# The last stage of a hybrid encoder layer as seven half-size products per phase

## The chip, the core and the metric

The kernel runs on one core of a Trainium2 chip. The metric is the device time of one execution in microseconds (us), the median of three runs; the profile shows one execution, and its span runs from the first to the last instruction. Five engines work beside each other: TensorE (PE) multiplies, with its weight load in a queue of its own (PEld), VectorE (DVE) and ScalarE (ACT) work on tiles in SBUF and PSUM, GpSimd (POOL) on tiles in SBUF, and SyncE (SP) here only issues transfers. They wait for each other by semaphores. TensorE's clock has two levels, 1.2 and 2.4 GHz; the profile gives the granted share of the higher one.

## The reference, cut to what matters

One encoder layer over 1536 tokens (1024 and 512) of width 1024. Two branches, an mLSTM and an attention, give two arrays of width 1024, each already multiplied by its gate path. The last stage multiplies each by its weights, gates the results, adds them, multiplies by a third matrix, adds the input and normalises the rows:

```python
    y_m = (h_mem * jax.nn.sigmoid(o_m.astype(f32)) * jax.nn.silu(z_m.astype(f32))).astype(x.dtype) @ w_mo
...
    y_a = (att * jax.nn.silu(z_a.astype(f32))).astype(x.dtype) @ w_ao

    merged = jax.nn.sigmoid(g_m) * y_m + jax.nn.sigmoid(g_a) * y_a
    return x + merged @ w_out
...
    y_prompt = _rmsnorm(xp, norm_final)
    y_sample = _rmsnorm(xs, norm_final)
```

All is float32. So each of the three products is 1024 by 1024 weights with 1024 by 1536 activations.

## The kernel before

The kernel has four stages, one after the other, each in a `Scope` that takes its semaphores and buffers, has a barrier at its start, and gives them back at its end: `project` (input products), `attend`, `mlstm`, and `finish`, the last one, which alone is changed. The branches' results lie in DRAM as `g_mem` and `g_att`, features by tokens, and the sigmoids of the gates in `p_feat`.

A float32 product is made of three in a faster format. Every operand is split into a high part, a rounded copy (ScalarE, `ACT.Copy` into a tile of type fp32r), and a low part, the operand less the high part (a subtraction on GpSimd, for the very first pieces on VectorE). `product` (L101 to L109) adds up high by high, low by high and high by low in one bank of PSUM, over the 8 parts of 128 of the contraction.

`finish` has three phases. In the first two, `w_mo` with `g_mem` and then `w_ao` with `g_att`, the output is feature-major: blocks of 128 features by 512 tokens, order `firsts`, 24 blocks a phase, 24 matmuls of 512 columns each. VectorE multiplies each full bank by its gate, loaded into `stage` (L2132, L2139). The first phase's blocks go to DRAM as `part`; in the second they come back in `add`, are added (L2142), and the sums in `stage` are split at once as activations of the third phase, `w_out`. Its output is token-major, 128 tokens by 512 features, order `seconds`: VectorE adds the input `x` (L2156), ScalarE squares and sums the row (L2117), the root and its reciprocal follow, and VectorE scales the row by it and by `norm_final` (L2167). SP stores it.

Whole operands in high and low parts stay in SBUF: `act_hi`, `act_lo` for all 1536 tokens and `w_hi`, `w_lo` for two units of 512 columns. Six banks of PSUM (`NB`) are in use. The order of SP's transfers is that of `finish_plan` (L1903), a list by hand, sorted by ticks, one tick per block; the order of the splits is `splits`. Each engine works through its own list in order, and an instruction that waits holds up all that stands behind it on its engine.

The first stage, `project`, already computes its products by the same seven-product scheme, with GpSimd and VectorE making sums and low parts (L623, L753 to L769) and VectorE adding from PSUM (L794).

Of the kernel before, what the change touches and what calls it, by code (L numbers as in the profile page):

```python
# [4 lines left out]
F32 = mybir.dt.float32  # L5
F32R = mybir.dt.float32r
ALU = mybir.AluOpType
# [1889 lines left out]
QBUFS = 3  # L1897
PHASES = 3
PER_PHASE = CB * 2 * NCH
QS = 2 * NCH  # L1900


def finish_plan():  # L1903

    plan = []

    def at(tick, kind, *n):
        plan.append((tick, len(plan), kind, n))

    at(-5.0, "weights", 0, 0)  # L1910
    at(-4.9, "rows", 0, 0, 0)
    at(-4.8, "rows", 0, 0, 1)
    at(-4.7, "weights", 0, 1)
    at(-4.6, "rows", 0, 0, 2)
    at(-4.5, "rows", 0, 0, 3)
    at(-4.4, "weights", 1, 0)
    at(-1.0, "gate", 0)
    at(-0.5, "weights", 1, 1)
    at(0.0, "gate", 1)
    at(0.5, "gate", 2)  # L1920
    for i in range(ACT_PCS):
        at(1.0 + i, "rows", 0, 1, i)
        at(5.0 + i, "rows", 0, 2, i)
        at(9.0 + i // 2, "rows", 1, 0, i)
        at(13.0 + 2.1 * (i // 2), "rows", 1, 1, i)
        at(18.5 + 10.0 * (i // 2), "rows", 1, 2, i)
    for phase in (1, 2):
        end = PER_PHASE * phase
        for h, tick in enumerate((-10.0, -2.9)):
            at(end + tick, "weights", 2 * phase, h)  # L1930
        for h, tick in enumerate((-1.8, 1.2)):
            at(end + tick, "weights", 2 * phase + 1, h)
    for q in range(2 * QS):
        if q < QS:
            at(4 * q + 4.9, "store part", q)
        if q >= QBUFS:
            late = 0.0 if q < QS + QBUFS else 3.6
            at(4 * (q - QBUFS) + 6.2 + late, "gate", q)
    for m in range(PER_PHASE):
        at(PER_PHASE + m - 1.3, "add", m)  # L1940
    plan.sort()
    return plan


def finish(nc, x, p_feat, g_mem, g_att, w_mo, w_ao, w_out, norm_final, part, y):
# [6 lines left out]
    with Scope(nc, "f") as sc:  # L1952
        act_hi = sc.sb("act_hi", [P, KT, T], F32R)
        act_lo = sc.sb("act_lo", [P, KT, T], F32R)
        w_hi = sc.sb("w_hi", [P, 2, KT, UNIT], F32R)
        w_lo = sc.sb("w_lo", [P, 2, KT, UNIT], F32R)
        raw = sc.sb("raw", [P, KT // 2, UNIT])
        act_raw = [sc.sb(f"act_raw{b}", [P, 2, CH]) for b in range(2)]
        add = sc.sb("add", [P, 2, CH])
        stage = sc.sb("stage", [P, QBUFS, 4, CH])  # L1960
        stat = sc.sb("stat", [P, 2, 4])
        acc = [sc.pb(f"acc{b}", [P, CH]) for b in range(NB)]

        xt = [a[:].rearrange("p a b -> p (a b)") for a in act_raw]
        yt = [stage[:, 0, 2 * b:2 * b + 2, :].rearrange("p a b -> p (a b)") for b in range(2)]
        gain = add[:].rearrange("p a b -> p (a b)")

        raw_loaded = sc.sem("raw_loaded")
        w_hi_made, w_lo_made = sc.sem("w_hi_made"), sc.sem("w_lo_made")
        act_loaded = sc.sems("act_loaded", 2)  # L1970
        act_hi_made = sc.sem("act_hi_made")
        act_lo_made = sc.sems("act_lo_made", 2)
        acc_full = sc.sem("acc_full")
        evacuated = sc.sems("evacuated", NB)
        gate_loaded, part_stored = sc.sems("gate_loaded", QBUFS), sc.sems("part_stored", QBUFS)
        add_loaded, gated = sc.sems("add_loaded", 2), sc.sem("gated")
# [279 lines left out]
```

## Time and profile before

| | |
|---|---|
| median of 3 runs | 2481.69 us (2481.43 to 2484.13) |
| profiled execution: span (its own time is the span and what lies around it; the median stands 2.3 us above) | 2479.4 us |
| TensorE busy, whole span | 2293.3 us, 92% |
| VectorE, ScalarE, GpSimd busy | 1598.3, 1221.5, 1143.1 us |
| last stage, first to last start of a matmul | 2069.0 to 2471.4 us |
| mean granted clock of TensorE | 0.975 |

A page of the profile gives the busy time of each engine, then the chain of work that ended last. A timeline row has start, duration, engine, line, operation and tiles; "x4" means four such operations merged into one row, and a bracket holds the idle time before it and what ended it. A tile name stands for all buffers of that name; the first letter is the stage (a, t, m, f). L106 to L108 are the three matmuls of `product`.

### The profile page before, as it was taken

The page shows a single profiled execution, that of the slowest core. Times are in us where ns is not written, and L with a number is a line of the kernel's source. Part 1 is how long each engine was busy: PE and PEld are TensorE (multiplying, and loading weights), DVE is VectorE, ACT ScalarE, POOL GpSimd, SP SyncE. Part 2 cuts the span into 40 slices and gives each one's busy share as a digit, 9 for nine tenths or more (in the row PEclk, how much of TensorE's full clock was granted, in tenths as well). Part 3 has the DMA queues.
Part 4 walks back from the last instruction along what each step waited for, and adds up shares of the span by engine and source line. Part 5 has one row for each costly group of instructions (what it writes and reads, how often), then busy time and mean ns, then how long its engine had stood idle before and what let it go on. Part 6 is the DMA issues. An engine that isn't in the chain of part 4 may idle for free. (4 is left out here: it accounts for less than half of the span.)

```text
span 2479.4 us, 38165 instructions
## 1 busy us (share of the span) xinstructions
PE 2293.3 (92%) x14261; PEld 2105.2 (85%) x14261; DVE 1598.3 (64%) x2159; ACT 1221.5 (49%) x1956; POOL 1143.1 (46%) x626
## 2 busy tenths in 40 slices
PE   5999999999999999999969998989689995999998
PEld 5999999999999999999957777777578884888887
DVE  5566786767657667776548887888588872113222
ACT  4234653455533564345437887878578762220121
POOL 1455555545345545655437777777400003443420
PEclk9999999999999999999989999999899997999999
DMA  3334444465634444444352322321245525663332
GB/s 129 120 117 150 132 156 150 140 215 180 223 120 137 138 133 148 151 155 159 115 178 86 94 92 82 94 71 33 61 149 165 160 78 186 221 208 99 126 120 85
DMA packets 203457, 331.88 MB, mean 134 GB/s; under 512 B 10288, under 2 KB 96144, under 8 KB 203280
## 3 DMA queue, kind: packets, MB, share of 16 engines
q1 hardware_dynamic: 177712, 275.57, 34.2%
q10 hardware_dynamic: 25568, 54.01, 5.8%
q8 instruction: 104, 1.70, 0.3%
q14 instruction: 73, 0.60, 0.1%
HBM read 223.18 MB, written 106.37 MB: 133 GB/s over the span
## 5 line engine op out<-in xcount | busy, mean ns | idle before, releaser
L623 POOL TENSOR_TENSOR a_w_lo<-a_raw,a_w_hi 128x1024 fp32r<-128x1024 f32 (+1 forms) x152 | 394.3, 2595 | 321.6 <-ACT a_w_hi L960 321.4
L1082 PE MATMUL a_acc<-a_w_hi,a_act_hi 128*128 128x256 f32 (+1 forms) x1512 | 435.1, 288 | 11.2 <-DVE a_stage L794 8.5
L1083 PE MATMUL a_acc<-a_w_lo,a_act_hi 128*128 128x256 f32 (+1 forms) x1512 | 430.6, 285 | 0.0
L1084 PE MATMUL a_acc<-a_w_hi,a_act_lo 128*128 128x256 f32 (+1 forms) x1512 | 430.5, 285 | 0.0
L1082 PE MATMUL a_acc<-a_act_hi,a_w_hi 128*128 128x384 f32 x1120 | 381.7, 341 | 16.4 <-DVE a_stage L794 12.1
L1084 PE MATMUL a_acc<-a_act_hi,a_w_lo 128*128 128x384 f32 x1120 | 376.0, 336 | 0.0
L1083 PE MATMUL a_acc<-a_act_lo,a_w_hi 128*128 128x384 f32 x1120 | 375.8, 336 | 0.0
L1783 POOL TENSOR_TENSOR t_prob<-t_prob,t_rsum 128x1024 f32<-128x1024 f32 (+1 forms) x192 | 308.2, 1609 | 126.0 <-DVE t_rsum L1803 126.0
L960 ACT ACTIVATE a_w_hi<-a_raw 128x1024 fp32r<-128x1024 f32 (+1 forms) x190 | 201.4, 1060 | 330.8 <-PE a_acc L1084 324.0
L1082 PEld LDWEIGHTS a_acc<-a_w_hi,a_act_hi 128*128 128x128 f32 x1512 | 292.3, 193 | 13.1 <-issue 9.6
L1083 PEld LDWEIGHTS a_acc<-a_w_lo,a_act_hi 128*128 128x128 f32 x1512 | 292.2, 193 | 0.0
L1084 PEld LDWEIGHTS a_acc<-a_w_hi,a_act_lo 128*128 128x128 f32 x1512 | 292.1, 193 | 0.0
L794 DVE TENSOR_TENSOR a_stage<-a_parts,a_acc 128x768 f32<-128x768 f32 (+2 forms) x152 | 144.2, 948 | 164.1 <-PE a_acc L1084 163.8
L1082 PEld LDWEIGHTS a_acc<-a_act_hi,a_w_hi 128*128 128x128 f32 x1120 | 211.4, 189 | 20.8 <-issue 15.9
L2086 POOL TENSOR_TENSOR f_w_lo<-f_raw,f_w_hi 128x512 fp32r<-128x512 f32 x48 | 63.7, 1357 | 354.1 <-ACT f_w_hi L2102 354.1
L1799 DVE TENSOR_REDUCE t_nmax<-t_scr 128x1 f32<-128x1024 f32 (+1 forms) x192 | 199.4, 1039 | 35.7 <-PE t_scr L1862 35.5
L1809 DVE TENSOR_TENSOR t_pt_lo<-t_flip,t_pt_hi 128x512 fp32r<-128x512 f32 x320 | 206.9, 680 | 18.3 <-issue 10.3
L1862 PE MATMUL t_scr<-t_k,t_q 128*128 128x512 f32 x640 | 185.8, 406 | 29.7 <-DMA t_k<-stacks 19.5
L1830 ACT ACTIVATE t_prob<-t_scr,t_nmax 128x1024 f32<-128x1024 f32 (+1 forms) x192 | 187.5, 977 | 49.1 <-DVE t_nmax L1799 33.5
L1083 PEld LDWEIGHTS a_acc<-a_act_lo,a_w_hi 128*128 128x128 f32 x1120 | 211.5, 189 | 0.0
L1084 PEld LDWEIGHTS a_acc<-a_act_hi,a_w_lo 128*128 128x128 f32 x1120 | 211.2, 189 | 0.0
L1871 PE MATMUL t_flip<-t_ident,t_prob 128*128 128x128 f32 x1280 | 183.6, 277 | 25.5 <-DVE t_pt_lo L1809 25.3
(217 smaller groups left out, 5045.5 us busy)
## 6 DMA issues: line engine op xcount, KB each, us to landing
a_raw<-w_in SPq DMA_DIRECT2D x56, 1024.0 KB, 5.3
p_feat<-a_stage ACTq DMA_DIRECT2D x40, 768.0 KB, 4.3
stacks<-a_guest SPq DMA_DIRECT2D x72, 256.0 KB, 2.7
a_raw<-w_in SPq DMA_DIRECT2D x32, 512.0 KB, 4.7
p_tok<-a_stage ACTq DMA_DIRECT2D x20, 768.0 KB, 3.6
t_q<-stacks SPq DMA_DIRECT2D x8, 1536.0 KB, 6.5
t_k<-stacks SPq DMA_DIRECT2D x16, 768.0 KB, 8.9
m_raw<-p_feat SPq DMA_DIRECT2D x24, 512.0 KB, 4.0
```

Of the source, the lines that this page charges most:

```text
L623: nc.gpsimd.tensor_sub(slot_of(w_lo, r, b), weights_of(r, b), slot_of(w_hi, r, b).bitcast(F32))\
L794: ins = nc.vector.tensor_add(out, known[:, :, skip:], a[:, :, skip:])
L960: nc.scalar.activation(slot_of(w_hi, r, b), weights_of(r, b), ACT.Copy).then_inc(hi_made, 1)
L1082: nc.tensor.matmul(out, s_hi, m_hi, start=begin, stop=False)
L1083: nc.tensor.matmul(out, s_hi, m_lo, start=False, stop=False)
L1084: last = nc.tensor.matmul(out, s_lo, m_hi, start=False, stop=end)
L1783: nc.gpsimd.tensor_mul(prob[n % 3][:, 0:w], prob[n % 3][:, 0:w], rsum[:, 1, n % 4:n % 4 + 1].to_broadcast([P, w])).then_inc(normed, 1)
L1799: nc.vector.tensor_reduce(out=nmax[:, n % 4:n % 4 + 1], in_=scr[n % 2][:, 0:w], axis=AX.X, op=ALU.max, negate=True).then_inc(max_made, 1)
L1809: nc.vector.tensor_sub(pt_lo[b][place(m, i)], flip[x % FLIPS][:], pt_hi[b][place(m, i)].bitcast(F32)).then_inc(lo_made[x % FLIPS], 1)
L1830: nc.scalar.activation(prob[n % 3][:, 0:w], scr[n % 2][:, 0:w], ACT.Exp, bias=nmax[:, n % 4:n % 4 + 1], accum_out=rsum[:, 0, n % 4:n % 4 + ...
L1862: ins = nc.tensor.matmul(scr[n % 2][:, i * CH:(i + 1) * CH], q_t[s][:, hd % 2, q * P:(q + 1) * P], k_t[s][:, part, keys], start=(part == 0 ...
L1871: ins = nc.tensor.transpose(flip[x % FLIPS][:, j, :], prob[n % 3][:, (4 * i + j) * P:(4 * i + j + 1) * P], ident[:])
```

## The change

The three products of `finish` are computed by Strassen's scheme in Winograd's form. Each operand is cut into four parts: activations `a11` to `a22` (halves of the tokens, 768 each, by halves of the contraction, 512), weights `b11` to `b22` (halves of the contraction by halves of the features). Seven products of half size, `F11`, `F12`, `F7`, `F6`, `F5`, `F3`, `F4`, take the place of eight. Four of them need sums of activation parts ("a sum", VectorE) and four need sums of weight parts ("b sum", GpSimd), made in place in the raw buffers. Every product's operands are split just ahead of it: high parts on ScalarE, "a low" on VectorE (128 by 768), "b low" on GpSimd (128 by 512), into two sets of buffers by turns, four pieces each.

The results are combined in two buffers, `first` and `second`: F11 is copied out of PSUM by ScalarE, the others are added to the buffers by VectorE ("evacuate": one addition for F12, F7, F3, F4 and two for F6, F5). When a quarter of the output is complete (after F12, F5, F3, F4), GpSimd multiplies it by its gate, in 4 tiles of 128 by 768. In the first phase, now `w_ao` with `g_att`, it is stored to `part`; in the second, `w_mo` with `g_mem`, `part` is loaded and VectorE adds it ("merge"). Three quarters of the merged result are written straight into the raw places of the third phase's operands, the fourth goes by DRAM. In the third phase, GpSimd adds `x` ("add rows", "add x", pieces of 128 by 512) to the partial sums, and the rows are squared, scaled and stored in halves of 512.

`finish_plan` now orders all engines, one tick per product. The matmuls of the first two phases have 384 columns, two to a tile of 768 tokens; those of the third have 512. PSUM holds one product at a time in four tiles of two banks. The first loads come in four pieces, and the first product runs over them piece by piece. The scope has 57 semaphores, 35 before. The diff, cut:

```diff
@@ -1894,51 +1894,109 @@
...
-QBUFS = 3
-PHASES = 3
-PER_PHASE = CB * 2 * NCH
-QS = 2 * NCH
+HT2 = T // 2
+HB = CH
+KB = KT // 2
+MT, ROWT = HB // P, HT2 // P
+PRODS = 7
+NPHASE = 3
+F11, F12, F7, F6, F5, F3, F4 = range(PRODS)
+BLOCKS = (F12, F5, F3, F4)
+EVACUATIONS = (0, 1, 1, 2, 2, 1, 1)
+A_ROLE = {F11: "a11", F12: "a12", F7: "a21", F6: "a21", F5: "a11", F3: "a21", F4: "a22"}
+B_ROLE = {F11: "b11", F12: "b21", F7: "b12", F6: "b12", F5: "b11", F3: "b22", F4: "b12"}
+A_SUMS, B_SUMS = (F7, F6, F5, F3), (F7, F6, F5, F4)
+A_PLACES = ({"a11": 0, "a12": 1, "a21": 2, "a22": 3},) * 2 + ({"a11": 3, "a12": 1, "a21": 2, "a22": 0},)
+B_PLACES = {"b11": 0, "b12": 1, "b21": 2, "b22": 3}
+A_PART = {"a11": (0, 0), "a12": (0, 1), "a21": (1, 0), "a22": (1, 1)}
+B_PART = {"b11": (0, 0), "b12": (0, 1), "b21": (1, 0), "b22": (1, 1)}
+NTILE, GATES = 7, 4
+OUTS = ((0, 0), (1, 1), (0, 1), (1, 0))
...
+    plan = {e: [] for e in ("sp", "pool", "act", "dve", "pe")}
...
+    for phase in range(NPHASE):
+        base = PRODS * phase
+        count = tiles_of(phase)
+        last = phase == NPHASE - 1
+        for j in range(PRODS):
+            g = base + j
+            for k in range(KB):
+                ready = g - (0.6 if g == PRODS * 2 else 0.93) + 0.1 * k
+                at("act", ready, "b high", g, k)
+                at("act", ready + 0.01, "a high", g, k)
+                at("pool", ready + 0.06, "b low", g, k)
+                at("dve", ready + 0.06, "a low", g, k)
+                if j in A_SUMS:
+                    at("dve", g - 1.38 + 0.09 * k, "a sum", g, k)
+                if j in B_SUMS:
+                    at("pool", g - 1.45 + 0.09 * k, "b sum", g, k)
+            for m in range(count):
+                done = g + (m + 1) / count
+                at("pe", g + m / count, "product", g, m)
+                if j == F11:
+                    at("act", done + 0.02, "copy", phase, m)
+                else:
+                    at("dve", done + 0.02, "evacuate", g, m)
+                if j == F12 and last:
+                    at("pool", done + 0.3, "add rows", m)
+                if j in BLOCKS and not last:
+                    n = BLOCKS.index(j) * MT + m
+                    late = 0.08
+                    at("pool", done + late, "gate", phase, n)
+                    if phase == 0:
+                        at("sp", done + 0.25, "store part", n)
+                    else:
+                        at("dve", done + 0.2, "merge", n)
+                        if j == BLOCKS[0]:
+                            at("sp", done + 0.3, "store merged", n)
+        if not last:
+            for n in range(len(BLOCKS) * MT):
+                use = base + BLOCKS[n // MT] + (n % MT + 1) / MT
+                at("sp", use - 0.75 if phase else use - 0.9, "load gate", phase, n)
+                if phase:
+                    at("sp", use - 0.5, "load part", n)
+    at("sp", -3.0, "load first")
+    for i, (what, role) in enumerate((("a", "a12"), ("b", "b21"), ("a", "a21"), ("b", "b12"), ("b", "b22"), ("a", "a22"))):
+        at("sp", -2.0 + 0.1 * i, f"load {what}", 0, role)
...
+        end = PRODS * phase
+        for tick, what, role in ((-1.6, "b", "b11"), (-1.5, "a", "a11"), (-1.45, "a", "a12"), (-1.3, "b", "b21"),
+                                 (-0.9, "a", "a21"), (-0.85, "b", "b22"), (0.02, "b", "b12"), (0.05, "a", "a22")):
+            if what == "b" or phase == 1:
+                at("sp", end + tick, f"load {what}", phase, role)
+    at("sp", PRODS * 2 - 1.35, "load merged")
+    base = PRODS * 2
+    at("sp", base + 0.6, "load rows")
+    for n in range(3 * ROWT):
+        if n < ROWT:
+            use = base + F6 + (n + 1) / ROWT + 0.15
+        else:
+            use = base + F5 + ((n - ROWT) // 2 + 1) / ROWT + 0.2 + 0.05 * (n % 2)
+        at("sp", use - 0.9, "load x", n)
+        at("pool", use, "add x", n)
...
     with Scope(nc, "f") as sc:
...
+        plan = finish_plan()
+        a_raw = [sc.sb(f"a_raw{i}", [P, KB, HT2]) for i in range(4)]
+        b_raw = [sc.sb(f"b_raw{i}", [P, KB, HB]) for i in range(4)]
+        a_hi = [sc.sb(f"a_hi{i}", [P, KB, HT2], F32R) for i in range(2)]
+        a_lo = [sc.sb(f"a_lo{i}", [P, KB, HT2], F32R) for i in range(2)]
+        b_hi = [sc.sb(f"b_hi{i}", [P, KB, HB], F32R) for i in range(2)]
+        b_lo = [sc.sb(f"b_lo{i}", [P, KB, HB], F32R) for i in range(2)]
+        first, second = sc.sb("first", [P, MT * HT2]), sc.sb("second", [P, MT * HT2])
+        tile = sc.sb("tile", [P, NTILE * HT2])
+        stat = sc.sb("stat", [P, TT, 5])
+        acc = [sc.pb(f"acc{i}", [P, 2, CH]) for i in range(MT)]
...
+                for _, _, kind, n in plan["sp"]:
+                    if kind == "load first":
+                        for k in range(KB):
+                            sp.dma_start(b_raw[0][:, k, :], b_source(0, "b11")[:, k, :]).then_inc(b_head[k], 16)
+                            sp.dma_start(a_raw[0][:, k, :], a_source(0, "a11")[:, k, :]).then_inc(a_head[k], 16)
+                    elif kind == "load a":
+                        phase, role = n
+                        old = PRODS * (phase - 1)
+                        if phase:
+                            if role == "a11":
+                                sp.wait_ge(gated, gates_made(0, 2 * MT - 1))
...
+                        s = a_place(phase, role)
+                        sp.dma_start(a_raw[s][:], a_source(phase, role)).then_inc(a_loaded[s], 16)
...
+                    elif kind == "load gate":
...
+                        else:
+                            sp.wait_ge(merged, CREDIT + i - GATES + 1)
+                        t, f = OUTS[i // MT]
+                        row = gate_row[phase] + f * HB + i % MT * P
+                        sp.dma_start(cut(s), p_feat[row:row + P, t * HT2:(t + 1) * HT2]).then_inc(gate_loaded[s], 16)
...
+                for _, _, kind, n in plan["pool"]:
+                    if kind == "b sum":
...
+                        b = {role: b_raw[s][:, k, :] for role, s in B_PLACES.items()}
+                        if j == F7:
+                            await_b(pool, g, k, "b22")
+                            await_b(pool, g, k, "b12")
+                            ins = nc.gpsimd.tensor_sub(b["b12"], b["b22"], b["b12"])
...
+                        ins.then_inc(b_summed, 1)
+                    elif kind == "b low":
+                        g, k = n
+                        pool.wait_ge(b_hi_made, splits_made(g, k))
+                        nc.gpsimd.tensor_sub(b_lo[g % 2][:, k, :], b_rawk(g, k), b_hi[g % 2][:, k, :].bitcast(F32)).then_inc(b_lo_made, 1)
+                    elif kind == "gate":
...
+                        pool.wait_ge(gate_loaded[s], gate_loads(phase, i))
+                        pool.wait_ge(evacuated, evacuations(PRODS * phase + j, m))
+                        src = {F12: piece(second, 0, m), F5: a_raw[a_place(0, "a11")][:, m, :],
+                               F3: piece(first, 0, m), F4: piece(second, 0, m)}[j]
+                        nc.gpsimd.tensor_mul(cut(s), cut(s), src).then_inc(gated, 1)
...
+                    elif kind == "add x":
...
+                        pool.wait_ge(x_loaded[i % 3], CREDIT + 16 * (i // 3 + 1))
+                        pool.wait_ge(evacuated, count)
+                        where = piece(buffer, 2, t % ROWT)
+                        nc.gpsimd.tensor_add(where, where, x_cut[i % 3]).then_inc(x_added, 1)
...
+                for _, _, kind, n in plan["act"]:
+                    if kind == "b high":
...
+                        if g >= 2:
+                            act.wait_ge(multiplied, tiles_done(g - 2, tiles_of((g - 2) // PRODS) - 1))
+                        nc.scalar.activation(b_hi[g % 2][:, k, :], b_rawk(g, k), ACT.Copy).then_inc(b_hi_made, 1)
...
+                for _, _, kind, n in plan["dve"]:
+                    if kind == "a sum":
...
+                        if j == F7:
+                            await_a(g, k, "a11")
+                            await_a(g, k, "a21")
+                            ins = nc.vector.tensor_sub(a["a21"], a["a11"], a["a21"])
...
+                        ins.then_inc(a_summed, 1)
+                    elif kind == "a low":
+                        g, k = n
+                        dve.wait_ge(a_hi_made, splits_made(g, k))
+                        nc.vector.tensor_sub(a_lo[g % 2][:, k, :], a_rawk(g, k), a_hi[g % 2][:, k, :].bitcast(F32)).then_inc(a_lo_made, 1)
+                    elif kind == "evacuate":
+                        g, m = n
+                        phase, j = divmod(g, PRODS)
+                        dve.wait_ge(multiplied, tiles_done(g, m))
...
+                        if j == F12:
+                            dve.wait_ge(copied, copies_made(phase, m))
+                            if phase:
+                                dve.wait_ge(gated, gates_made(phase - 1, 3 * MT + old_tile(phase, m)))
+                            nc.vector.tensor_add(two, one, bank(phase, m)).then_inc(evacuated, 1)
...
+                        elif j == F6:
+                            dve.wait_ge(evacuated, evacuations(g - 1, m))
+                            nc.vector.tensor_add(two, two, bank(phase, m)).then_inc(evacuated, 1)
+                            nc.vector.tensor_add(one, one, bank(phase, m)).then_inc(evacuated, 1)
...
+                    elif kind == "merge":
...
+                        dve.wait_ge(part_loaded[part_slot(i) - GATES], CREDIT + 16 * (i // (NTILE - GATES) + 1))
+                        dve.wait_ge(gated, gates_made(1, i))
...
+                            out = cut(s)
+                        else:
+                            role = {1: "a22", 2: "a12", 3: "a21"}[i // MT]
+                            out = a_raw[a_place(2, role)][:, m, :]
+                        nc.vector.tensor_add(out, cut(s), cut(part_slot(i))).then_inc(merged, 1)
...
+                def await_operands(g, k):
+                    pe.wait_ge(a_lo_made, splits_made(g, k))
+                    pe.wait_ge(b_lo_made, splits_made(g, k))
...
+                for k in range(KB):
+                    await_operands(0, k)
+                    for m in range(MT):
+                        for h in range(2):
+                            ins = feature_step(0, m, k, h)
...
+                for _, _, kind, n in plan["pe"]:
+                    g, m = n
...
+                    await_bank(g, m)
+                    for k in range(KB):
+                        if m == 0:
+                            await_operands(g, k)
+                        if phase < 2:
+                            for h in range(2):
+                                ins = feature_step(g, m, k, h)
+                        else:
+                            b, o = g % 2, slice(m * P, (m + 1) * P)
+                            ins = triple(bank(phase, m), a_hi[b][:, k, o], a_lo[b][:, k, o], b_hi[b][:, k, :], b_lo[b][:, k, :],
...
+                    ins.then_inc(multiplied, 1)
```

## Rows read from the trace of the kernel before

**Rows 1.** Windows: us, busy us of each engine, clock, DMA share, GB/s.
```profile
2070.00:2080.00 10.00, 4.35 (x11) 2.96 (x9) 2.55 (x2) 4.08 (x6) 3.92 (x5) 0.67 0.59 210
...
2220.00:2230.00 10.00, 10.00 (x45) 8.27 (x45) 2.98 (x4) 3.74 (x6) 3.03 (x3) 1.00 0.95 345
...
2280.00:2300.00 20.00, 20.00 (x90) 16.57 (x89) 5.52 (x8) 2.17 (x3) 1.03 (x1) 1.00 0.40 144
```
**Rows 2.** By tile, f_acc: duration ns min/median/max, first and last start.
```profile
L106 PE MATMUL f_acc<-f_act_hi,f_w_hi x384: 389/389/764, 2069.0 to 2340.4; 128*128 128x512 f32 x192
...
L108 PE MATMUL f_acc<-f_w_hi,f_act_lo x192: 388/389/389, 2341.5 to 2471.4; 128*128 128x512 f32 x192
```
**Rows 3.** Timeline of TensorE, 512 columns, then 384: start, duration, what.
```profile
2087.45 0.39 PE L106 MATMUL f_acc<-f_act_hi,f_w_hi 128*128 128x512 f32 x1
...
2090.85 0.39 PE L106 MATMUL f_acc<-f_act_hi,f_w_hi 128*128 128x512 f32 x1
...
1150.09 0.33 PE L1083 MATMUL a_acc<-a_act_lo,a_w_hi 128*128 128x384 f32 x1
...
1155.99 0.33 PE L1084 MATMUL a_acc<-a_act_hi,a_w_lo 128*128 128x384 f32 x1
```
**Rows 4.** Timelines of VectorE and GpSimd, 2210 to 2345 us.
```profile
2227.12 0.69 DVE L2139 TENSOR_TENSOR f_stage<-f_stage,f_acc 128x512 f32<-128x512 f32 x1 [3.96 <-PE f_acc L108]
...
2255.11 0.69 DVE L2142 TENSOR_TENSOR f_stage<-f_stage,f_add 128x512 f32<-128x512 f32 x1
...
2260.55 2.78 DVE L2142 TENSOR_TENSOR f_stage<-f_stage,f_add 128x512 f32<-128x512 f32 x1
...
2211.57 5.05 POOL L2086 TENSOR_TENSOR f_w_lo<-f_raw,f_w_hi 128x512 fp32r<-128x512 f32 x4 [5.95 <-ACT f_w_hi L2102]
...
2226.97 5.50 POOL L2086 TENSOR_TENSOR f_w_lo<-f_raw,f_w_hi 128x512 fp32r<-128x512 f32 x4 [10.36 <-ACT f_w_hi L2102]
...
2255.45 10.14 POOL L2091 TENSOR_TENSOR f_act_lo<-f_stage,f_act_hi 128x1024 fp32r<-128x1024 f32 x4 [9.88 <-ACT f_act_hi L2112]
```
**Rows 5.** The same two timelines, 100 to 150 us (first stage).
```profile
104.12 1.22 DVE L759 TENSOR_TENSOR a_rest<-a_rest,a_raw 128x1024 f32<-128x1024 f32 x1
...
104.16 3.44 POOL L623 TENSOR_TENSOR a_w_lo<-a_raw,a_w_hi 128x1024 fp32r<-128x1024 f32 x1 [1.91 <-ACT a_w_hi L960]
```
**Rows 6.** By tile, durations ns: f_add, f_raw, f_act_raw, a_acc.
```profile
L2142 DVE TENSOR_TENSOR f_stage<-f_stage,f_add x24: 691/693/2782, 2217.0 to 2342.1; 128x512 f32<-128x512 f32 x24
...
L2102 ACT ACTIVATE f_w_hi<-f_raw x48: 612/616/633, 2063.4 to 2356.6; 128x512 fp32r<-128x512 f32 x48
...
L2086 POOL TENSOR_TENSOR f_w_lo<-f_raw,f_w_hi x48: 1261/1292/2257, 2064.1 to 2359.4; 128x512 fp32r<-128x512 f32 x48
...
L2091 POOL TENSOR_TENSOR f_act_lo<-f_act_raw,f_act_hi x20: 2380/2396/2837, 2107.4 to 2243.2; 128x1024 fp32r<-128x1024 f32 x20
...
L794 DVE TENSOR_TENSOR a_stage<-a_parts,a_acc x152: 917/949/980, 50.1 to 1254.7; 128x768 f32<-128x768 f32 x144, 128x744 f32<-128x744 f32 x4, 128x792 f32<-128x792 f32 x4
```
**Rows 7.** Timeline of the last stage's head, in brackets idle time before.
```profile
2058.22 0.37 SPq L2026 DMA_DIRECT2D f_raw<-w_mo  x1
...
2069.02 0.76 PE L106 MATMUL f_acc<-f_act_hi,f_w_hi 128*128 128x512 f32 x1 [18.27 <-DVE f_act_lo L2125]
...
2081.03 0.76 PE L106 MATMUL f_acc<-f_act_hi,f_w_hi 128*128 128x512 f32 x1 [6.68 <-DVE f_act_lo L2125]
```
**Rows 8.** SP's queue, waits: total us, times, longest.
```profile
SPq L2015 <- PEq L2015: 2.9, 1, 2.9
```
**Rows 9.** DMA issues by line: KB each, median us to landing.
```profile
f_add<-part SPq DMA_DIRECT2D x24, 256.0 KB, 2.6
```
**Rows 10.** Timelines of the last stage's end: VectorE, ScalarE, SP's queue.
```profile
2471.85 0.69 DVE L2156 TENSOR_TENSOR f_stage<-f_act_raw,f_acc 128x512 f32<-128x512 f32 x1 [4.66 <-PE f_acc L108]
...
2472.61 1.06 ACT L2117 ACTIVATE f_act_raw<-f_stage 128x1024 f32<-128x1024 f32 x1 [9.31 <-DVEq L2160]
...
2475.73 0.34 SPq L2076 DMA_DIRECT2D y<-f_stage  x1
```

More of the change, by code:

```diff
@@ L1952, in finish @@
     with Scope(nc, "f") as sc:
[L1953 to L1973, printed above, removed]
@@ new lines, in gates_made, with old_tile, gate_slot, gate_loads @@
+        def gates_made(phase, n):
+            return CREDIT + phase * len(BLOCKS) * MT + n + 1
+        def old_tile(phase, m):
+            return ((m + 1) * CH - 1) // HT2 if phase == NPHASE - 1 else m
+        def gate_slot(phase, n):
+            return n % NTILE if phase == 0 else n % GATES
+        def gate_loads(phase, n):
+            s = gate_slot(phase, n)
+            before = sum(q % NTILE == s for q in range(len(BLOCKS) * MT)) if phase else 0
+            return CREDIT + 16 * (before + (n // GATES if phase else n // NTILE) + 1)
@@ new lines, in stores_of, with cut, part_slot, piece @@
+        def stores_of(slot):
+            return CREDIT + 16 * sum(q % NTILE == slot for q in range(len(BLOCKS) * MT))
+        def cut(s):
+            return tile[:, s * HT2:(s + 1) * HT2]
+        def part_slot(n):
+            return GATES + n % (NTILE - GATES)
+        def piece(buffer, phase, m):
+            n = HT2 if phase < NPHASE - 1 else CH
+            return buffer[:, m * n:(m + 1) * n]
+        def halves(ap, phase):
+            return ap.rearrange("p (h t) -> p h t", h=2) if phase < NPHASE - 1 else ap
@@ new lines, in bank, with out_piece @@
+        def bank(phase, m):
+            return acc[m][:, :, 0:HT2 // 2] if phase < NPHASE - 1 else acc[m // 2][:, m % 2, :]
+        def out_piece(t, h):
+            half, m = divmod(t, ROWT)
+            if half == 0:
+                return piece(tile if h == 0 else first, 2, m)
+            return piece(second, 2, m) if h == 0 else piece(y22, 2, m)
+        y22 = a_raw[a_place(2, "a11")][:].rearrange("p a b -> p (a b)")
+        spare = a_raw[a_place(2, "a12")][:].rearrange("p a b -> p (a b)")
@@ L2015, in finish, with x_piece @@
+        gain, junk = spare[:, 0:D], [spare[:, D + CH * h:D + CH * (h + 1)] for h in range(2)]
+        x_cut = [tile[:, (GATES + i) * HT2:(GATES + i) * HT2 + CH] for i in range(3)]
+        def x_piece(n):
+            if n < ROWT:
+                return n, 1, first, evacuations(2 * PRODS + F6, n)
+            m, other = divmod(n - ROWT, 2)
+            return ROWT + m, 0 if other else 1, second if other else y22, evacuations(2 * PRODS + F5, m)
         nc.all_engine_barrier()
```

528 lines of the change are left out of this document (302 added, 226 removed).

## Prediction

> **What bounds the kernel now.** I read the windows of the last stage first [rows 1]: from 2084 us on, TensorE is busy all of each window at clock 1.00, while VectorE and GpSimd are busy for a third of it or less. The instructions by tile give its ends [rows 2]: first matmul at 2069.0, last one started at 2471.4, 1728 in all. The timeline gives the step [rows 3]: 15 matmuls of 512 columns take 3.40 us, 0.2267 each, so 1728 take 391.7 us; the other 10.7 us of the 402.4 lie in the head. So the last stage is bound by TensorE alone, and fewer columns would shorten it, if nothing else becomes the bound. The reader should look next at what the two helper engines do when both work [rows 4, 5], since the change gives them several times the work.
>
> **TensorE's term.** Seven products of half size replace eight. In the first two phases a product is 4 tiles x 4 k x 2 halves x 3 = 96 matmuls of 384 columns, in the third 6 x 4 x 3 = 72 of 512. 384 columns stood in the first stage: 34 steps in 5.90 us, 0.1735 each [rows 3]. So 2 x 672 x 0.1735 = 233.2, and 504 x 0.2267 = 114.3, together 347.5 us: 44.2 less than 391.7. A product is 16.7 us (16.3 in the third phase).
>
> **The port's term.** VectorE subtracting or adding two SBUF operands and GpSimd doing the same never run together. At 2260.55 a VectorE add that takes 0.69 alone takes 2.78, ending 0.7 after the third of GpSimd's four subtractions, and those four take 10.14 in place of 4 x 2.40: VectorE held them up by 0.54 [rows 4, 6]. At 104.16 GpSimd's 2.40 became 3.44, by 1.04, next to a VectorE operation of 1024 [rows 5]. So they take turns at something that I call the port, and their times add up: VectorE 0.54 for 512 elements, 1.04 for 1024, and midway 0.79 for 768 (an estimate); GpSimd 1.26 for 512 (5.05/4) [rows 4], 2.40 for 1024 [rows 6], midway 1.83 for 768. VectorE with one operand in PSUM is not held up: 0.69 at 2227.12 amid four GpSimd subtractions [rows 4], and 152 of 768 lie within 917 to 980 ns [rows 6].
>
> A phase of the changed stage puts on that port:
> - VectorE: 28 "a low" and 16 "a sum" of 768: 44 x 0.79 = 34.8 us.
> - GpSimd: 28 "b low" and 16 "b sum" of 512: 44 x 1.26 = 55.4.
> - First and second phase: 16 gates of 768 on GpSimd, 29.3. Second: 16 merges on VectorE, 12.6. Third: 6 "add rows" and 18 "add x" of 512 on GpSimd, 30.2.
>
> That is 119.5, 132.1 and 120.4, in sum 372.0 us, more than TensorE's 347.5. So the bound moves from TensorE to the port, and most of the 44 us saved is lost there. Both engines work through their lists in order, so a gate or merge listed ahead of the next product's splits delays these, and TensorE behind them. The worst places, port work against TensorE's time of one product: F6 of the second phase, behind the sums (8.2), three gates (5.5) and four merges (3.2), with its own splits 8.2: 25.1 against 16.7; F6 of the third, 24 against 16.3; F4 of the third, behind "b sum" (5.0) and ten "add x" (12.6): 25.8 against 16.3. Splits can't run further ahead: ScalarE's "high" waits for the product two before.
>
> A rule of the Trainium skill bears on the gates, as no row above shows a VectorE operation beside a GpSimd multiplication. SBUF — State Buffer, section Who interferes with whom: a VectorE operation with two SBUF inputs and a GpSimd operation that reads SBUF block each other wholly, whatever they compute. The rows agree for subtractions, with the 2.78 us above. By the rule the sum is the 372.0; were the multiplications exempt, the 32 gates (58.6) would fall out, 313.4, and TensorE's 347.5 would be the bound, which is the first rival.
>
> **Other parts.** PSUM additions are 32 x 0.95 = 30.4 us a phase on VectorE [rows 6] (third: 48 x 0.69 = 33), off the port, so I cost them at nothing: GpSimd, with 85 us a phase, is to use the port meanwhile. If that cover is gone, they cost up to 94 us (second rival). ScalarE has 8 copies per product, 4 x 0.62 [rows 6] and 4 of 768 at about 0.85 (estimate between 0.62 and 1.06 [rows 6, 10]), 6 us of 16.7: nothing. Loads: some 24.6 MB in the second phase in 132 us is 186 GB/s, against 345 reached [rows 1].
>
> **Head.** The scope takes 57 semaphores in place of 35; SP waited 2.9 us at the barrier behind the old ones [rows 8], 0.083 each, so first load 1.8 later than 2058.2 [rows 7], at 2060.0 (bounds 0 and 3 us later). Now 256 KB, landing in 2.6 [rows 9], starts the work in place of 1 MB: b11's first piece split by ScalarE (0.62), the port starts at 2063.4 and the first matmul stands near 2066, 3 us sooner than now; the 6.7 us gap at 2074 [rows 7] goes too. But F7's sums need seven operands, 8.9 MB: 25.8 us at 345 GB/s, 27 with the landing, so 2087. Until then the port has 16.4 us of splits in 23.6: 7.2 idle.
>
> **Sum.** 2063.4 + 372.0 + 7.2 + 5 = 2447.6 for the last split. The 5 is for other idle time of the port (three "add x" buffers reloaded in 2.6 + 0.4 us [rows 9, 10] against 1.26 of work, POOL at a gate whose tile isn't evacuated), between 0 and the 94 above; I take it near 0, as GpSimd has the longer list and arrives late, when its inputs are there. The last product may start 2.0 before the last split (pieces come every 2.05, its first tile uses 0.68 each) and takes 16.3: 2461.9. Behind it, now 7.8 us from 2471.6 to 2479.4 [rows 2, 10]; Square on half a row saves 0.4: 7.4, so 2469.3. The span now is 2479.4: 10.1 us less. The profiled execution's span stands 2.3 below the median of the runs, 2481.7, which I keep: **2471.6 us, 0.4% faster.** About 0.2%, 5 us, is what a measurement can tell from no change.
>
> **Rivals.**
> - *The port does not outlast TensorE* (multiplications exempt, or GpSimd faster in new shapes). Then 2066 + 347.5 + some 2.5 at the half clock of the start [rows 1, 7] + 7.4 = 2423, so 2426. Against it: every pair of rows that I found. 6%.
> - *GpSimd stands at the head of its list while VectorE adds from PSUM* (slower). Gates and "add x" wait for "evacuate", which lies in VectorE's list behind splits that wait for the port; then neither uses it. Price: the uncovered share of 94 us. From (10.1 + 5)/94 = 16% beyond the forecast it is slower by over 0.2%; at 30% +28, 2500. For it: after F6 and F5 VectorE has two additions per tile, and merges wait for gates in turn. Against it: VectorE's own list is the shorter. 24%.
> - *Loads late at the two changes of phase.* SP issues in order; "load a" of the second phase waits for F5's gates, those for the port, with every load behind it in SP's queue waiting too; 1.57 MB is 4.6 us at 345 GB/s. Some 5 us at each change: 2482, no change. 16%.
>
> **Chances.** The forecast as worked out, 2457 (no idle beyond the head, less 10 us of error in the prices) to 2477: 54%. So faster 54 + 6 = 60%, same 16%, slower 24%. For 8 in 10 the range runs from 2452 to 2500: the first rival lies outside below, and of the second its worst part above. The likeliest case alone is 2457 to 2477.
>
> **What would show it.** Right: in the middle of the phases GpSimd is busy for over 90% of a window, TensorE for 85 to 95%, waiting for "a low" or "b low"; VectorE's subtractions average well above 0.9 us, its PSUM additions 0.95; 384 columns step by 0.1735; TensorE's longest waits lie before F6 and F4. Wrong: TensorE at 99% (first rival), GpSimd idle behind "evacuate" or behind loads (the others), or the clock at half level over many products because of these waits, which I priced at nothing since a product that waits for the port has the time.

## The result and the profile after

The changed kernel takes 2504.96 us (2504.11 to 2505.6, 4 runs) against 2481.56 (2480.61 to 2484.13, 4 runs): ratio 1.0095, 95% interval 1.0081 to 1.0109. It is slower, 33.4 us above the forecast and outside its range. The profiled execution has a span of 2503.8 us at clock 0.963.

Windows of the last stage answer to [rows 1]: us, busy us of TensorE, weight loads, VectorE, ScalarE and GpSimd, clock, DMA share, GB/s.

```profile
2120.00:2130.00 10.00, 7.88 (x34) 7.15 (x35) 7.06 (x6) 1.74 (x3) 10.00 (x7) 0.83 0.68 236
2220.00:2230.00 10.00, 10.00 (x60) 10.00 (x59) 4.35 (x4) 1.37 (x2) 10.00 (x6) 1.00 0.36 112
2310.00:2320.00 10.00, 8.43 (x31) 8.07 (x32) 5.76 (x6) 0.63 (x1) 6.42 (x4) 0.66 0.69 228
2450.00:2460.00 10.00, 3.27 (x6) 1.67 (x6) 4.27 (x6) 5.78 (x12) 4.17 (x4) 0.50 0.14 54
```

Up to about 2300 it looks much as forecast: GpSimd is full in both of the first two windows, TensorE full in one and short of work in the other (over all of 2090 to 2300, GpSimd is busy 85% of the time and TensorE 94%; where GpSimd is not full, from 2140 to 2150 and from 2260 to 2280, VectorE is). The last two rows differ: no engine is full there. Groups of instructions, 2090 to 2436 us, answer to [rows 4, 6]: busy us and mean ns, then idle time before them.

```profile
L2387 DVE TENSOR_TENSOR f_a_lo<-f_a_raw,f_a_hi 128x768 fp32r<-128x768 f32 x73 | 117.0, 1629 | 28.7 <-ACT f_a_hi L2322 28.7
L2436 DVE TENSOR_TENSOR f_a_raw<-f_tile 128x768 f32<-128x768 f32 x12 | 18.7, 1559 | 19.3 <-POOL f_tile L2281 19.3
L2417 DVE TENSOR_TENSOR f_first<-f_first,f_acc 128x768 f32<-128x768 f32 x8 | 7.5, 944 | 0.0
...
L2272 POOL TENSOR_TENSOR f_b_lo<-f_b_raw,f_b_hi 128x512 fp32r<-128x512 f32 x72 | 127.8, 1795 | 9.4 <-ACT f_b_hi L2308 9.4
L2281 POOL TENSOR_TENSOR f_tile<-f_tile,f_second 128x768 f32<-128x768 f32 x16 | 36.7, 2300 | 12.3 <-DVE f_second L2425 9.6 <-DVE f_second L2397 2.7
```

"a low" takes 1.63 us in the mean, an addition from PSUM of the same shape 0.94. Around the change to the second phase the timelines of GpSimd and then VectorE show gates alone and beside "a low":

```profile
2177.34 5.44 POOL L2281 TENSOR_TENSOR f_tile<-f_tile,f_first 128x768 f32<-128x768 f32 x3
2195.01 6.89 POOL L2281 TENSOR_TENSOR f_tile<-f_tile,f_second 128x768 f32<-128x768 f32 x3
2185.45 0.96 DVE L2387 TENSOR_TENSOR f_a_lo<-f_a_raw,f_a_hi 128x768 fp32r<-128x768 f32 x1 [10.24 <-ACT f_a_hi L2322]
2195.15 9.53 DVE L2387 TENSOR_TENSOR f_a_lo<-f_a_raw,f_a_hi 128x768 fp32r<-128x768 f32 x4
```

Three gates take 5.44 us while VectorE stands idle and 6.89 beside "a low"; four "a low" take 9.53, where one alone takes 0.96. So a multiplication holds up VectorE's subtractions and is held up by them. The second row of the groups above shows VectorE idle for 19.3 us at merges, for a gate. The timelines of GpSimd, then VectorE, in F3 of the second phase show how:

```profile
2312.78 1.82 POOL L2281 TENSOR_TENSOR f_tile<-f_tile,f_first 128x768 f32<-128x768 f32 x1
2316.67 1.82 POOL L2281 TENSOR_TENSOR f_tile<-f_tile,f_first 128x768 f32<-128x768 f32 x1 [2.07 <-DVE f_first L2420]
...
2314.70 0.96 DVE L2436 TENSOR_TENSOR f_a_raw<-f_tile 128x768 f32<-128x768 f32 x1 [2.17 <-POOL f_tile L2281]
2315.58 0.95 DVE L2420 TENSOR_TENSOR f_first<-f_first,f_acc 128x768 f32<-128x768 f32 x1
2318.60 0.96 DVE L2436 TENSOR_TENSOR f_a_raw<-f_tile 128x768 f32<-128x768 f32 x1 [2.07 <-POOL f_tile L2281]
```

Gate, merge, addition, gate: each waits for the one before on the other engine, 3.9 us a tile, because in VectorE's list a merge stands ahead of the next tile's addition. By tile, first and last start of TensorE's matmuls, answering to [rows 2]:

```profile
L2455 PE MATMUL f_acc<-f_a_hi,f_b_hi x448: 334/334/689, 2065.0 to 2328.8; 128*128 128x384 f32 x150
L2455 PE MATMUL f_acc<-f_b_hi,f_a_hi x168: 387/389/797, 2330.5 to 2478.4; 128*128 128x512 f32 x168
```

Behind the last matmul, at 2478.8, come 25.0 us. Two timelines of the end answer to [rows 10]; ScalarE first:

```profile
2435.36 0.83 ACT L2322 ACTIVATE f_a_hi<-f_a_raw 128x768 fp32r<-128x768 f32 x1
2450.55 0.63 ACT L2343 ACTIVATE f_a_raw<-f_first 128x512 f32<-128x512 f32 x1 [14.36 <-DMA f_a_raw<-norm_final]
...
2451.80 0.61 ACT L2308 ACTIVATE f_b_hi<-f_b_raw 128x512 fp32r<-128x512 f32 x1
```

The first square waits for the gain, and the high parts of F4's last two pieces stand behind it in ScalarE's list. The gain's load stands in SP's queue behind all 18 "load x" and was issued at 2445.4. Then VectorE:

```profile
2479.57 0.68 DVE L2425 TENSOR_TENSOR f_second<-f_second,f_acc 128x512 f32<-128x512 f32 x1
2481.04 0.21 DVE L2440 TENSOR_SCALAR f_stat<-f_stat 128x1 f32<-128x1 f32 x1 [0.79 <-ACT f_a_raw L2343]
2481.52 0.16 DVE L2445 RECIPROCAL f_stat<-f_stat 128x1 f32<-128x1 f32 x1 [0.27 <-ACT f_stat L2348]
2481.72 0.75 DVE L2449 SCALAR_TENSOR_TENSOR f_second<-f_second,f_stat,f_a_raw 128x512 f32<-128x512 f32 x1
2482.39 0.74 DVE L2449 SCALAR_TENSOR_TENSOR f_a_raw<-f_a_raw,f_stat 128x512 f32<-128x512 f32 x1
2483.05 0.68 DVE L2425 TENSOR_TENSOR f_second<-f_second,f_acc 128x512 f32<-128x512 f32 x1
```

A tile is added, squared on ScalarE, averaged, rooted on ScalarE, inverted and scaled before VectorE takes the next: 3.48 us a tile at F4, and 4.10 at F3 (2463.18, 2467.28, 2471.38 are starts of its additions), where TensorE needs 2.72.

### The profile page after: what moved, and what is told of

Its sections match the earlier page's. It is cut to its first block and busy times, and to the rows that moved or that the text cites. A ratio compares the mean times of both kernels' runs of the same rounds, so it can differ in the third digit from the quotient of the medians.

```text
span 2503.8 us, 39118 instructions
## 1 busy us (share of the span) xinstructions
PE 2272.0 (91%) x14381; PEld 2120.3 (85%) x14381; DVE 1829.8 (73%) x2331; ACT 1283.6 (51%) x2078; POOL 1338.0 (53%) x734
## 5 line engine op out<-in xcount | busy, mean ns | idle before, releaser
L2272 POOL TENSOR_TENSOR f_b_lo<-f_b_raw,f_b_hi 128x512 fp32r<-128x512 f32 x84 | 145.9, 1755 | 296.7 <-ACT f_b_hi L2308 296.6
L623 POOL TENSOR_TENSOR a_w_lo<-a_rest,a_w_hi 128x1024 fp32r<-128x1024 f32 (+1 forms) x38 | 104.2, 2742 | 223.5 <-ACT a_w_hi L960 223.5
```

The costliest lines, as they stand in the source:

```text
L623: nc.gpsimd.tensor_sub(slot_of(w_lo, r, b), weights_of(r, b), slot_of(w_hi, r, b).bitcast(F32))\
L2272: nc.gpsimd.tensor_sub(b_lo[g % 2][:, k, :], b_rawk(g, k), b_hi[g % 2][:, k, :].bitcast(F32)).then_inc(b_lo_made, 1)
```

## The experiments

Ten versions, each against the kernel before on the same chip. The last four columns are of the profiled execution, in us: first matmul of the third phase, end of the last split ("a low" or "b low"), start of the last matmul, and from there to the end of the span. Line numbers of the versions differ by the lines moved.

| version | median us | ratio to before (95%) | third phase | last split | last matmul | to the end |
|---|---|---|---|---|---|---|
| changed kernel | 2504.96 | 1.0095 (1.0081 to 1.0109) | 2330.5 | 2461.3 | 2478.8 | 25.0 |
| 1 gain early | 2497.33 | 1.0067 (1.0052 to 1.0082) | 2334.5 | 2460.9 | 2476.0 | 22.5 |
| 2 normalisation later | 2488.24 | 1.0036 (1.0025 to 1.0047) | 2330.9 | 2457.1 | 2473.8 | 12.6 |
| 3 = 1 + 2 | 2484.1 | 1.0016 (1.0007 to 1.0025) | 2329.4 | 2456.6 | 2473.1 | 9.2 |
| 4 = 3 + merges later | 2475.7 | 0.9985 (0.9975 to 0.9994) | 2322.1 | 2448.6 | 2464.4 | 9.2 |
| 5 = 4, narrow gates | 2443.82 | 0.9848 (0.9831 to 0.9864) | 2299.4 | 2417.7 | 2433.2 | 9.2 |
| 6 = 4, b sum and b low on VectorE | 2447.83 | 0.9868 (0.9849 to 0.9888) | 2310.9 | 2417.8 | 2432.1 | 14.7 |
| 7 = 4, b low on VectorE | 2459.41 | 0.9908 (0.9891 to 0.9924) | 2317.9 | 2427.1 | 2441.4 | 16.9 |
| 8 = 6, gain late again | 2451.76 | 0.9887 (0.9871 to 0.9904) | 2306.2 | 2420.0 | 2436.8 | 12.6 |
| 9 = changed kernel, b sum and b low on VectorE | 2477.47 | 0.9990 (0.9981 to 1.0000) | 2317.0 | 2433.9 | 2451.5 | 24.9 |
| 10 = 6, gates on VectorE too | 2440.54 | 0.9839 (0.9823 to 0.9856) | 2304.1 | 2411.7 | 2425.9 | 14.8 |

**1, the gain early.**

```diff
-    at("sp", base + 4.9, "load gain")
+    at("sp", base + 3.75, "load gain")
```

> One edit: the load of the gain moves in SP's list from behind all 18 loads of x to behind about ten of them. Theory A (ScalarE's list stood at its first square, which waits for the gain, and the high parts of F4 behind it): the 14.4 us wait of ScalarE goes, F4's last split ends near 2448 in place of 2461.3, and since the chain of twelve normalisations (4.09 us and 3.48 us a tile) then starts as much sooner, the end moves by 10 to 14 us: 2491 to 2495 us. Rival B (the port itself is later than I worked out, so that the splits of F4 would have come no sooner): ScalarE waits less, GpSimd's b low comes as late as before, the last split moves by under 3 us, and the time stays within 2502 to 2506.

Between the ranges of the two: 0.28% of 2481, 7 us less. ScalarE's wait for the gain is gone, but the last split (this execution's stage began 3 us later) comes 126.4 us after the third phase's first matmul in place of 130.8, 4 us sooner and not 13. Windows of this version show why:

```profile
2440.00:2450.00 10.00, 8.56 (x38) 6.76 (x36) 6.05 (x7) 4.99 (x10) 10.00 (x8) 1.00 0.30 100
2450.00:2460.00 10.00, 3.47 (x7) 1.92 (x8) 6.47 (x11) 3.81 (x11) 10.00 (x7) 0.63 0.39 136
```

GpSimd is now full to 2460: most of ScalarE's 14.4 us had been covered by sums with x that were due anyway. I had sized this wait by its length; rival B was right about most of it.

**2, the normalisation later in VectorE's list**

```diff
-        at("dve", done + 0.12, "mean", t)
-        at("act", done + 0.13, "root", t)
-        at("dve", done + 0.14, "normalise", t)
+        at("dve", done + 0.287, "mean", t)
+        at("act", done + 0.297, "root", t)
+        at("dve", done + 0.474, "normalise", t)
...
-for h in range(2)]
+for h in range(4)]
...
-nc.scalar.activation(junk[h],
+nc.scalar.activation(junk[h + 2 * (t % 2)],
```

> One edit: in VectorE's list the mean of a tile and its normalisation stand one and two tiles later, so that the next tile's addition from PSUM goes ahead of them (with it four scratch rows for the squares in place of two). The gain stays late. Theory A: the step per tile falls from 4.09 and 3.48 us to TensorE's 2.72, the stretch from the last matmul to the end from 25.0 us to 8 to 12, and the time to 2486 to 2492 us. Rival C (a tile needs what VectorE and ScalarE do for it, in whatever order: 0.68 + 0.75 x 2 + small ones on VectorE and two squares on ScalarE): the step stays at 3.4 us or more and the time above 2498.

Nearly as theory A had it: 12.6 us behind the last matmul (8 to 12 expected) in place of 25.0, and 0.59% of 2481, 15 us, off the time. VectorE's timeline has no idle time left between two tiles:

```profile
2468.73 0.68 DVE L2425 TENSOR_TENSOR f_second<-f_second,f_acc 128x512 f32<-128x512 f32 x1
2469.33 0.20 DVE L2440 TENSOR_SCALAR f_stat<-f_stat 128x1 f32<-128x1 f32 x1
2469.46 0.15 DVE L2445 RECIPROCAL f_stat<-f_stat 128x1 f32<-128x1 f32 x1
2469.64 0.75 DVE L2449 SCALAR_TENSOR_TENSOR f_tile<-f_tile,f_stat,f_a_raw 128x512 f32<-128x512 f32 x1
2470.31 0.75 DVE L2449 SCALAR_TENSOR_TENSOR f_first<-f_first,f_stat,f_a_raw 128x512 f32<-128x512 f32 x1
2470.97 0.68 DVE L2425 TENSOR_TENSOR f_second<-f_second,f_acc 128x512 f32<-128x512 f32 x1
```

The step is 2.24 us, below TensorE's 2.72 (VectorE works off what has piled up), so rival C falls. The last split moved too (2457.1): its high part stood behind squares that had waited for VectorE's chain.

**3, both.**

> Both edits, the gain early and the normalisation later in VectorE's list. Theory A: the gains add up, as the one shortens the wait ahead of the last product and the other the stretch behind it: F4's last split near 2448, last matmul near 2464, end 8 to 12 us later, 2472 to 2478 us, so below the kernel before's 2481.6. Rivals B and C: above 2490.

The tail is 9.2 us as expected, but the time, 2484.1, is above the kernel before: 0.79% of 2481, 20 us, is nearly the sum of the two edits (7 and 15), and the last split still ends at 2456.6, not 2448. So these two edits explain the tail and not the late splits.

**4, the merges later.**

```diff
-                        at("dve", done + 0.2, "merge", n)
+                        at("dve", done + 0.3, "merge", n)
                         if j == BLOCKS[0]:
-                            at("sp", done + 0.3, "store merged", n)
+                            at("sp", done + 0.4, "store merged", n)
```

> As the run with both edits, and in the second phase each merge stands behind the next tile's addition from PSUM in VectorE's list (its store too). Theory: at F3 and F4 of the second phase a gate waited for VectorE's addition, that stood behind a merge, that waited for the gate before, some 2.07 us a tile. Without that the third phase's first matmul comes 3 to 8 us sooner than in the run with both edits, and so does the end: 2465 to 2472 us. Rival: the port is full there anyway, or the third phase's first operand (the merged block's load) sets its start: within 2 us of the run with both edits.

The third phase starts 7.3 us sooner and the time falls by 8.4, to 2475.7, the first version below the kernel before; the step is as expected, the time 4 us above the range, which started from a lower version 3. From 2331 to the last split the port has no gap over 0.5 us.

**5, the gates narrow**, on version 4:

```diff
-  nc.gpsimd.tensor_mul(cut(s), cut(s), src).then_inc(gated, 1)
+  nc.gpsimd.tensor_mul(cut(s)[:, 0:16], cut(s)[:, 0:16], src[:, 0:16]).then_inc(gated, 1)
```

> On the version with gain, normalisation and merges moved: the 32 gates multiply 16 of their 768 columns, so that nearly all of the gating is left out. Theory A (GpSimd's multiplication takes turns with VectorE's operations on two SBUF operands, and this bounds phases one and two): 32 x 1.8 = 57 us of that work go, phases one and two fall to about 91 and 104 us of it and TensorE's 116.6 bounds them, so the third phase's first matmul comes at 2303 to 2310 in place of 2322.1, and the time is 2456 to 2464 us. Rival (the gates are off the path that sets the pace, which the splits of VectorE and GpSimd alone would set): first matmul within 4 us of 2322, time within 4 us of 2475.7.

The third phase's first matmul comes 22.7 us sooner, at 2299.4, and the time is 31.9 us less: both below their ranges, the time by 12 us (the third phase is shorter too, 133.8 us to its last matmul against 142.3; in part because version 4 still has three gates of the second phase in its beginning). So the multiplications do hold up the splits. Windows of the first phase show TensorE as the bound:

```profile
2120.00:2130.00 10.00, 10.00 (x60) 10.00 (x59) 10.00 (x9) 5.13 (x8) 10.00 (x6) 1.00 0.01 2
2160.00:2170.00 10.00, 10.00 (x60) 10.00 (x59) 2.77 (x3) 0.63 (x1) 4.44 (x7) 1.00 1.03 384
```

**6 and 7, work from GpSimd to VectorE**, on version 4. Version 6 also moves "b sum", its operations with it:

```diff
-                at("pool", ready + 0.06, "b low", g, k)
+                at("dve", ready + 0.06, "b low", g, k)
...
-                    at("pool", g - 1.45 + 0.09 * k, "b sum", g, k)
+                    at("dve", g - 1.45 + 0.09 * k, "b sum", g, k)
```

> On the same version: b sum and b low move from GpSimd to VectorE, 44 operations of 512 a phase, 1.26 us each there and 0.54 here. Theory A (the two engines' operations exclude each other, so the one on which an operation is shorter should have it): the shared work falls by 44 x 0.72 = 32 us a phase, to about 88, 100 and 89 us, VectorE's own work is 90 to 112 of TensorE's 116.6 us a phase, and TensorE becomes the bound: last matmul near 2425 to 2432, the time 2434 to 2446 us. Rival (the engines are limited each by its own list; VectorE, busy nine tenths of the time, gets 24 us a phase more): at or above 2476 us.

> On the same version: only b low moves to VectorE, b sum stays on GpSimd. Theory A: the shared work falls by 28 x 0.72 = 20 us a phase, to some 99, 112 and 100 us: below TensorE's 116.6 and 114, but with no room in the second phase: 2440 to 2456 us. Rival: VectorE gets 15 us a phase more, at or above 2476 us.

Version 7 measured 2459.41 and version 6 2447.83, 16 and 28 us below version 4 and 3.4 and 1.8 us above their ranges: in version 6 VectorE gets 44 operations more a phase, and the kernel becomes faster. Windows of version 6, two phases:

```profile
2090.00:2200.00 110.00, 110.00 (x636) 110.00 (x635) 101.91 (x114) 36.56 (x54) 42.84 (x16) 1.00 0.51 187
2200.00:2310.00 110.00, 104.06 (x574) 101.44 (x573) 105.54 (x116) 32.01 (x47) 34.00 (x13) 0.97 0.46 161
```

In the first phase TensorE never waits. In the second VectorE is nearly full, and what is left of turns shows in its groups, 2090 to 2436 us (here L2361 is "a low", L2387 "b low", L2436 a merge):

```profile
L2361 DVE TENSOR_TENSOR f_a_lo<-f_a_raw,f_a_hi 128x768 fp32r<-128x768 f32 x76 | 86.6, 1140 | 5.3 <-ACT f_a_hi L2296 5.3
L2387 DVE TENSOR_TENSOR f_b_lo<-f_b_raw,f_b_hi 128x512 fp32r<-128x512 f32 x76 | 63.5, 835 | 1.2 <-ACT f_b_hi L2282 1.2
L2436 DVE TENSOR_TENSOR f_a_raw<-f_tile 128x768 f32<-128x768 f32 x12 | 16.1, 1340 | 3.1 <-POOL f_tile L2255 2.8 <-DMA f_tile<-part 0.2
```

The tail of 14.7 us is VectorE's backlog of normalisations: they follow each other without a gap, 2.24 us a tile, until 2443.5, 11 us after the last matmul.

**8, the gain late again**, on version 6 (the edit of version 1 undone).

> The version with b sum and b low on VectorE, with one edit undone: the load of the gain stands behind all 18 loads of x again. Theory A, as mended by the first runs (ScalarE's wait for the gain is real, but where the two helper engines are full of other work until then, little is late because of it): here they are not, ScalarE would do its first square at 2407.5 and now waits until about 2417.5, F4's last split comes near 2423 in place of 2417.8, and the time rises by 4 to 8 us, to 2452 to 2456. Rival (the wait costs nothing here too): within 1.5 us of 2447.8.

2451.76: 3.9 us more, just below the range, and the intervals of the two ratios overlap, so the times alone do not show it. The traces do: counted from the third phase's first matmul, the last split ends after 113.8 us in place of 106.9 and the last matmul starts after 130.6 in place of 121.2 (counted from the stage's first matmul they come 4.8 and 7.3 us later); VectorE uses the delay to work off normalisations, so that the tail is 2 us shorter. ScalarE's waits show the length of the changed kernel, of which again only a part reaches the end:

```profile
ACT f_a_raw L2317 <- DMA f_a_raw<-norm_final: 14.9, 1, 14.9
```

**9, the move of version 6 alone**, in the changed kernel.

> The changed kernel with one edit alone: b sum and b low on VectorE; gain, normalisation and merges as in the changed kernel. Theory A: the splits come as early as in the version with all the edits, some 5 us later for the merges and 5 for the gain, and behind the last split stands the serial chain of normalisations as in the changed kernel, 25 us after the last matmul: 2468 to 2480 us. So the turns alone are worth some 25 to 35 us of the changed kernel's 2505, and below the kernel before. Rival (the turns matter little, and the three edits of order gave most of the 57 us): above 2490.

2477.47: in the range, 1.05% of 2481 or 26 us below the changed kernel, and not to be told from the kernel before. The last split ends at 2433.9 and the tail is 24.9: splits and tail are separate losses.

**10, the gates on VectorE too**, on version 6.

```diff
-                    at("pool", done + late, "gate", phase, n)
+                    at("dve", done + late, "gate", phase, n)
```

> On the version with b sum and b low on VectorE: the 32 gates move to VectorE as well, so that GpSimd has only the sums with x in the third phase. VectorE's own work in the second phase becomes 44 x 0.87 + 44 x 0.60 + 32 x 0.87 + 32 x 0.87 = 120 us, just over TensorE's 116.6. Theory A: nothing is held up by GpSimd in the first two phases, where a merge or b low took 2.3 to 2.5 us beside a gate, and VectorE no longer waits for gates; the third phase's first matmul comes at 2301 to 2307 in place of 2310.9 and the time is 2437 to 2445 us. Rival (VectorE is now the engine that bounds, and 16 more operations of 0.87 a phase cost their 14 us): at or above 2450 us.

2440.54, in the range and the fastest: 1.6% below the kernel before. Without GpSimd in the first two phases the mean of the splits falls further:

```profile
L2352 DVE TENSOR_TENSOR f_a_lo<-f_a_raw,f_a_hi 128x768 fp32r<-128x768 f32 x76 | 78.4, 1032 | 3.6 <-ACT f_a_hi L2287 3.6
L2378 DVE TENSOR_TENSOR f_b_lo<-f_b_raw,f_b_hi 128x512 fp32r<-128x512 f32 x76 | 55.1, 725 | 0.0
```

(in the first two phases the means are 0.95 and 0.69; the rest is the third phase, where GpSimd adds x).

## Why the prediction was wrong, point by point

The miss of 33.4 us lies in four places, forecast against the profiled execution: last split 2447.6 against 2461.3, +13.7; from there to the end of the last matmul 14.3 against 17.9, +3.6; from there to the end of the span 7.4 against 24.6, +17.2; from the span to the median 2.3 against 1.2, -1.1.

- **TensorE's term: right, as far as it shows.** 110 us hold 636 matmuls of 384 columns in version 6, 0.173 each.
- **The port: right, its price 6 us too high.** From GpSimd's first split at 2062.8 to 2461.3 I took from the timelines the time in which GpSimd or a VectorE addition or subtraction of two SBUF operands ran: 365.8 us, against 372.0 forecast. Part of the difference is VectorE's price: a gate and an "a low" in turns take 2.53 us (the last two of the three in 6.89 above), against 1.83 + 0.79 = 2.62. In the rows behind that price the 0.54 falls on two VectorE additions, at 2255.11 and 2260.55, not on one. That the port was the bound is shown by versions 5, 6, 7 and 10: the same count is 366.3 us in version 4 and 316.3, 294.4, 313.7 and 269.5 in these, all 16 us or more below version 4 in time, and in versions 5, 6 and 10 TensorE is busy all of 2090 to 2200. The time does not follow the count alone: version 7, where VectorE itself is busy for 305 of the 320 us from 2090 to 2410, is 16 us slower than version 5. GpSimd's own list can't have been the bound instead: without waits it is 85 us of work a phase, against TensorE's 116.6. The Trainium skill, SBUF — State Buffer, section Who interferes with whom, makes VectorE and GpSimd exclude each other on their shared ports; this trace agrees for multiplications too: gates take 2.30 us in the mean behind F12 and F4, and 1.82 where VectorE has no such operation.
- **Its idle time: too small, 12.2 forecast against 32.7.** The head was 6.4 (7.2 forecast). For the rest I had put 5: it was 6.0 in the first phase, 14.8 from there to 2400, and 5.5 at the end around the wait for the gain. Some 7.5 of it goes with the merges (version 4: 7.3 in place of 14.8 from 2207 to 2400). This is the second rival, gates and merges in turn: in 18.3 of these 20.8 us VectorE was adding from PSUM, about 20% of the 94, and I had put the point from which it decides at 16%. By luck the work was 6.2 us less than forecast, and with that this rival alone would have given no change.
- **From the last split to the last matmul, +3.6.** I had priced the half clock at nothing. Behind the last split nothing hides it: after 2450 to 2460, where TensorE was busy for 3.27 of 10 us, the granted clock is 0.50, the 1.2 GHz level, over 2461.30 to 2465.30 as well, and nine steps of 512 columns take 4.01 us in place of 2.04. Then TensorE waits about 1 us for a bank whose addition stands behind VectorE's normalisations.

```profile
2461.30:2465.30 4.00, 3.99 (x9) 3.15 (x10) 2.29 (x6) 1.54 (x5) 0.00 (x0) 0.50 0.35 131
2476.21 0.49 PE L2455 MATMUL f_acc<-f_b_hi,f_a_hi 128*128 128x512 f32 x1 [1.01 <-DVE f_first L2420]
```

- **Behind the last product: the step that failed, +17.2.** "Behind it, now 7.8 us ... Square on half a row saves 0.4: 7.4" took the last tile's path from the kernel before and left out that VectorE's list puts a whole tile's normalisation, two trips to ScalarE among it, ahead of the next tile's addition. At 3.48 and 4.10 us a tile this chain outlasts TensorE's 2.72, and the last tiles pile up behind the product. Version 2 shows it. The order could be read in the change: "normalise" at done + 0.14, the next tile's "evacuate" a sixth and 0.02 after done.
- **ScalarE at nothing: wrong in kind, small in size.** Its 6 us of work per product were right; its place in order was not. The wait for the gain is 14.4 us long and worth some 7 in version 1 and about 4 in version 8 (less surely, as said there), as other work covered the rest.
- **Rivals.** The first fell (only with the gates gone, in version 5, or work moved off GpSimd is TensorE the bound in the first phase). No run took away the loads at the changes of phase, but the trace of the changed kernel speaks against them: ScalarE waits 10.8 us for `w_mo`, 6.9 for `g_mem` and 9.7 for the merged block, while the port, outside VectorE's additions from PSUM, is idle for 1.4 us around the first change and under 1 around the second. What TensorE's half clock costs in the stalled windows of the phases before (0.66 at 2310) was not tried by itself and stays open.
- **A reading.** "A third of it or less" holds for GpSimd in the kernel before only in the mean; from 2100 to 2120 it is busy for 13.4 of 20 us. The sum does not use it.

## What to carry to other kernels

Before pricing an engine at nothing, walk its written list tile by tile across the engines: a chain that goes out and back inside one tile, listed ahead of the next tile, sets the pace however idle each engine is. When two engines take turns at one resource, count the operations by what each costs that resource and give them to the engine that is quicker, even if its own time looks nearly full (VectorE was busy for 285 of 320 us in version 4, from 2090 to 2410, part of it spent waiting for its turn): 44 operations a phase moved from GpSimd (1.26 us each) to VectorE (0.6) were worth 26 us alone and 28 on top of the three edits of order. A wait is worth what it uncovers, not its length.

## What the runs showed of the hardware

- Rows of VectorE overlap: an operation on 768 elements shows 0.96 us, and the next begins 0.88 after its start (2314.70 to 2315.58 above); 512 elements show 0.68, and the next begins after 0.60 (2468.73 to 2469.33). So what VectorE can hold in a phase is better counted by the second number.
- Gates of 16 columns in place of 768 (version 5) took 0.21 to 0.22 us in 12 of 32 cases, mostly with no VectorE operation on two SBUF operands beside them, and 0.80 to 0.98 in the other 20, each with one. So the wait for a turn stays when the work is nearly gone. The 16 behind F12 and F4:

```profile
L2281 POOL TENSOR_TENSOR f_tile<-f_tile,f_second x16: 214/868/982, 2098.5 to 2304.3; 128x16 f32<-128x16 f32 x16
```
